# A written-out order for the first layer's attention stage, and memory outputs with queries on rows

## The diff under test

- The two lists and `merged` are replaced by an order written out for each chunk ("slot"). The rotary is cut in four units: `rc`, `rs` (the cosine and sine products), `rr` (the two sums) and `rk` (decayed keys), which serve chunk i + 2 in slot i. The squares become units of three heads (`sq`), done in the slot after their chunk. The scalings become a unit for each chunk (`w`); the groups of the square root are 0 to 2, 3 to 5, 6 and 7, and 8. Each slot holds two memory tiles; the two sample tiles are those of slot 4 and no longer the last.
- In `v` the probabilities are the weights and the memory values stream through (64 columns), so queries are on rows at once. The unit `u`, the copy to `mo_t` and the transpose back are gone. `o_ms` has two buffers.
- The tables have three semaphores instead of one, and each is waited for where it is used. The first loads are in another order: memory keys and memory queries ahead of the prompt's tables, the sample tables behind the loads of chunks 0 and 1.
- SP waits for the cosine and sine products, no longer for the sums, before it loads q and k two chunks on. The sample states are stored after chunk 6's outputs, apart from the prompt's.

```diff
-    norm_groups = [(0, 4), (4, 7), (7, N)]
...
+    norm_groups = [(0, 3), (3, 6), (6, 8), (8, N)]
+    tiles = [(2, x) if b == PT else (x, b) for b in chunks for x in range(2)]
...
+    def finishes(i):
+
+        units = [("n", j) for j, (_, end) in enumerate(norm_groups) if end == i]
+        for j, (start, end) in enumerate(norm_groups):
+            units += [("w", x) for x in range(start, end) if min(end + (x - start) // 2, N) == i]
         return units
...
+    def slot(i):
+        n, S = 2 * i, [("S", i, b) for b in range(batches_of(i))]
+        part = lambda x: S[len(S) * x // 4:len(S) * (x + 1) // 4] if len(S) > 1 else (S if x == 3 else [])
+        ahead, more = i + 1 < N, i + 2 < N
+        done = finishes(i)
+        units = [("i", i), ("t", n), ("sq", i - 1, 0), ("s", n + 1)]
+        units += [("rc", i + 2)] * more + part(0) + [("v", n), ("sq", i - 1, 1)] + done[:1]
+        units += [("q", i + 1), ("kk", i + 1)] * ahead + done[1:2] + part(1)
+        units += [("mq", i + 1)] * ahead + [("rs", i + 2)] * more + [("o", i)] + part(2) + [("t", n + 1)]
+        units += [("rr", i + 2)] * more + done[2:3] + [("s", n + 2)] * ahead + part(3) + [("v", n + 1)]
+        return units + [("rk", i + 2)] * more + done[3:]
+
+    order = [(x, i) for i in range(2) for x in ("rc", "rs", "rr", "rk")]
+    order[4:4] = [("mk", 0), ("mq", 0), ("q", 0), ("kk", 0), ("mk", 1), ("s", 0)]
+    for i in range(N):
+        order += slot(i)
+    order += [("sq", N - 1, 0), ("sq", N - 1, 1)] + finishes(N)
...
             load_qk(0)
-            for dst, src in ((kdec, tab_p["kdec"]), (qdec, tab_p["qdec"]), (dmask, tab_p["dmask"]),
-                             (sdec, tab_p["sdec"]), (kdec_s, tab_s["kdec"]), (qdec_s, tab_s["qdec"]),
-                             (dmask_s, tab_s["dmask"]), (sdec_s, tab_s["sdec"])):
-                sp.dma_start(dst[:], src).then_inc(tables_in, 16)
             sp.dma_start(mk[:], mem_k.rearrange("(m p) c -> p m c", p=P)).then_inc(mk_in, 16)
             load_mq(0)
+            for dst, src in ((kdec, tab_p["kdec"]), (qdec, tab_p["qdec"]), (dmask, tab_p["dmask"]),
+                             (sdec, tab_p["sdec"])):
+                sp.dma_start(dst[:], src).then_inc(tables_in, 16)
+            load_qk(1)
             load_v(0)
...
             for u in order:
-                if u[0] == "r" and u[1] + 2 < N:
-                    sp.wait_ge(rot_done, 2 * u[1] + 2)
+                if u[0] == "rs" and u[1] + 2 < N:
+                    sp.wait_ge(cos_done, u[1] + 1)
+                    sp.wait_ge(sin_done, u[1] + 1)
                     load_qk(u[1] + 2)
...
-                    for m in range(MT):
-                        for s in range(2):
-                            last = nc.tensor.matmul(g.ps[half_of(s), bank, 0:P],
-                                                    mv[:, m, c * P + s * DH:c * P + s * DH + DH], p_t[:, s, m],
+                    for s in range(2):
+                        for m in range(MT):
+                            last = nc.tensor.matmul(g.ps[:, bank, s * DH:s * DH + DH], p_t[:, s, m],
+                                                    mv[:, m, c * P + s * DH:c * P + s * DH + DH],
                                                     start=(m == 0), stop=(m == MT - 1))
...
-            def turn_out(u):
-                n = u[1]
-                wait_emptied(pe, ("v", n))
-                bank = take_bank(u)
-                nc.tensor.transpose(g.ps[:, bank, 0:P], mo_t[:], g.ident[:]).then_inc(filled(u), 1)
-
             pe.wait_ge(s_set, 4)
-            pe.wait_ge(tables_in, 16 * 14)
...
+            def squares(i, part):
+                R = rows_of(i)
                 act.wait_ge(o_copied, i + 1)
-                need(act, square_done, i)
-                for h in range(H_RET):
+                need(act, square_done, 2 * i + part - 1)
+                for h in range(part * 3, part * 3 + 3):
```

More of the change, by code:

```diff
@@ L844, in attend_a @@
-    tiles = [(c, b) for b in range(PT) for c in range(2)] + [(2, j) for j in range(DB // MB)]
-    N_T = 2 * PT
-    mem_s = lambda n: n >= N_T
+    norm_groups = [(0, 3), (3, 6), (6, 8), (8, N)]
+    tiles = [(2, x) if b == PT else (x, b) for b in chunks for x in range(2)]
+    mem_s = lambda n: tiles[n][0] == 2
     heads_of = lambda n: 1 if mem_s(n) else 2
     heads_before = [sum(heads_of(m) for m in range(n)) for n in range(len(tiles) + 1)]
[L850 to L860, removed]
-        return units
@@ L923, in attend_a @@
     cat_new = cat[PT][0:NS]
+    PI = chunks.index(PT)
+    norm_of = lambda x: next(j for j, (start, end) in enumerate(norm_groups) if start <= x < end)
     with nc.Block() as block:
@@ L991, in _, with store_states @@
             pool.wait_ge(qm_set, 1)
+            def store_states(dst, state):
+                for half in range(2):
+                    for c in range(3):
+                        pool.dma_start(dst[:, 2 * c + half].rearrange("b d e -> d b e"),
+                                       state[half * DK:half * DK + DK, :, c]).then_inc(s_stored.sem, 16)
             for u in order:
-                if u[0] == "mq" and u[1] == PT:
+                if u[0] == "mq" and u[1] == PI:
                     wait_emptied(pool, u)
-                    new = mq_t[:, PT % 2, :, 0:NS].rearrange("p c (b t) -> p c b t", b=DB)
+                    new = mq_t[:, PI % 2, :, 0:NS].rearrange("p c (b t) -> p c b t", b=DB)
                     for h in range(H_MEM):
@@ L1012, in _ @@
                                                ms_stored.sem, 16)
[L1013 to L1017 removed]
+                elif u[0] == "w":
+                    i = u[1]
+                    pool.wait_ge(r_done, i + 1)
+                    R = rows_of(i)
+                    pool.dma_start(cat[chunks[i]][0:R, 0:NV], zg[0:R, i]).then_inc(r_stored.sem, 16)
@@ L1018, in _ @@
                 elif u[0] == "S" and u[1] == N - 1:
                     wait_emptied(pool, u)
-                    for b in range(DB):
-                        wait_emptied(pool, ("S", chunks.index(PT), b))
-                    for half in range(2):
-                        for c in range(3):
-                            rows = slice(half * DK, half * DK + DK)
-                            pool.dma_start(ret_p[:, 2 * c + half].rearrange("b d e -> d b e"),
-                                           S[rows, PT % 2:PT % 2 + 1, c]).then_inc(s_stored.sem, 16)
-                            pool.dma_start(ret_s[:, 2 * c + half].rearrange("b d e -> d b e"),
-                                           S_new[rows, :, c]).then_inc(s_stored.sem, 16)
+                    store_states(ret_p, S[:, PT % 2:PT % 2 + 1])
+                elif u[0] == "o" and u[1] == PI + 2:
+                    for x in states_of(PI):
+                        wait_emptied(pool, x)
+                    store_states(ret_s, S_new)
@@ L1079, in outputs @@
                 pe.wait_ge(zv_in[i % 2], 16 * (i // 2) + 16)
-                if prompt(i):
+                if not prompt(i):
+                    pe.wait_ge(state_in_done, 16 * 6)
+                else:
                     before = prompt_before(i)
@@ L1266, in _ @@
                     center(u[1])
+                elif u[0] == "sq" and u[1] >= 0:
+                    squares(u[1], u[2])
                 elif u[0] == "n":
@@ L1396, in divide @@
                 if n > 0:
-                    wait_emptied(dve, ("u" if not mem_s(n - 1) else "v", n - 1))
+                    wait_emptied(dve, ("v", n - 1))
                 V.reciprocal(rsum[:, 0:h], sums[:, n % 2, 0:h]).then_inc(rsum_done, 1)
@@ L1401, in divide @@
                 if mem_s(n):
-                    need(dve, ms_stored, 16 * (n - N_T) * MB * H_MEM)
-                    V.tensor_scalar(o_ms[:], g.ps[:, bank_of(u), 0:N_MEM], rsum[:, 0:1], None, ALU.mult).then_inc(
-                        emptied(u), 1)
+                    V.tensor_scalar(o_ms[:, tiles[n][1]], g.ps[:, bank_of(u), 0:N_MEM], rsum[:, 0:1], None,
+                                    ALU.mult).then_inc(emptied(u), 1)
                     return
-                need(dve, mo_stored[n % 2], 16 * (n // 2))
+                need(dve, mo_stored[n % 2], 16 * sum(1 for m in range(n) if not mem_s(m) and m % 2 == n % 2))
                 V.tensor_tensor(mo[:, n % 2].rearrange("p (s d) -> p s d", s=2),
@@ L1422, in _ @@
                 elif u[0] == "n":
+                    norm(u[1])
+                elif u[0] == "w":
                     finish(u[1])
@@ L1425, in _ @@
                     row_max(u[1])
-                elif u[0] == "v" and not mem_s(u[1]):
-                    keep(u)
-                elif u[0] in ("u", "v"):
+                elif u[0] == "v":
                     divide(u)
```

136 lines of the change are left out of this document (64 added, 72 removed).

## The computation

```python
z = a @ w_in                                  # q, k: 6 heads x 64; v, g: 6 x 128; memory q: 4 x 64
q, k = rotary(q), rotary(k) * 64 ** -0.5
# retention, in chunks of 128 rows (or one of 8 for a sample), S carried from chunk to chunk
inner = (q @ k.T) * dmask
o = inner @ v + (q * qdec) @ S
S = sdec * S + (k * kdec).T @ v
r = silu(g) * head_norm(o)                    # per head: minus mean, over standard deviation
# memory attention, 256 memory rows, 4 heads
m = softmax(qm @ mk.T * 64 ** -0.5) @ mv
cat = concatenate([r, m])                     # times w_out in the next stage
```

## The kernel as it stood

| | us |
|---|---|
| runs shown | 3729.21, 3749.05, 3737.19; median 3737.19 |
| profiled execution | 3738.99, span of its instructions 3737.3 |
| TensorE busy | 3156.2 (84% of the span) |
| VectorE busy | 1344.4 (36%) |
| ScalarE busy | 1008.5 (27%) |
| the stage, first instruction of it to first of the next | 324.62 to 584.98 |
| mean granted clock of TensorE | 0.912 of full speed |

### Its profile

How to read it: one execution, slowest core, us unless ns; L and a number is a source line. 1 busy time by engine, 2 the same in 40 slices (tenths; PEclk the granted TensorE clock), 3 DMA queues, 4 the chain that set the end, 5 groups by cost and what they waited for, 6 DMA issues and landing times. The chain is left out here.

```text
span 3737.3 us, 49436 instructions
## 1 busy us (share of the span) xinstructions
PE 3156.2 (84%) x18449; PEld 2592.3 (69%) x18449; DVE 1344.4 (36%) x2379; ACT 1008.5 (27%) x2002; POOL 316.9 (8%) x717
## 2 busy tenths in 40 slices
PE   6995776799999699988775888888497999996994
PEld 4884545699999678767772444443287999995884
DVE  3211543444444323150112443443144444443223
ACT  4221332322222223151212333333132222222222
POOL 0010011010000000000000111112200100010000
PEclk9997677899999899989887999999798999997997
DMA  5215224311111254261109999999532111114354
GB/s 193 90 71 155 64 63 158 123 52 69 69 69 58 93 167 152 64 256 46 46 29 304 352 355 338 353 329 326 179 136 90 69 69 69 60 41 159 126 170 169
DMA packets 281838, 540.13 MB, mean 145 GB/s; under 512 B 32753, under 2 KB 160114, under 8 KB 271682
## 3 DMA queue, kind: packets, MB, share of 16 engines
q1 hardware_dynamic: 251874, 453.53, 35.5%
q0 software_dynamic: 24608, 65.45, 4.6%
q10 hardware_dynamic: 5184, 18.88, 1.2%
HBM read 450.92 MB, written 86.85 MB: 144 GB/s over the span
## 5 line engine op out<-in xcount | busy, mean ns | idle before, releaser
L1550 PE MATMUL ps<-a_lo,ffn_up_w_hi 128*128 128x364 f32 (+1 forms) x2112 | 467.8, 330 | 27.6 <-DVE ffn_up_w_lo L1510 27.6
L1550 PE MATMUL ps<-a_hi,ffn_up_w_hi 128*128 128x364 f32 (+1 forms) x2112 | 466.9, 329 | 0.0
L1550 PE MATMUL ps<-a_hi,ffn_up_w_lo 128*128 128x364 f32 (+1 forms) x2112 | 466.5, 329 | 0.0
L1550 PEld LDWEIGHTS ps<-a_lo,ffn_up_w_hi 128*128 128x128 f32 x2112 | 367.6, 188 | 28.4 <-DVE ffn_up_w_lo L1510 28.4
L1715 PE MATMUL ps<-ffn_down_w_hi,ffn_down_y_lo 128*128 128x512 f32 x792 | 312.6, 395 | 73.8 <-DVE ffn_down_w_lo L1690 73.7
L1550 PEld LDWEIGHTS ps<-a_hi,ffn_up_w_hi 128*128 128x128 f32 x2112 | 367.7, 188 | 0.0
L1550 PEld LDWEIGHTS ps<-a_hi,ffn_up_w_lo 128*128 128x128 f32 x2112 | 367.1, 188 | 0.0
L1495 ACT ACTIVATE ffn_up_up<-ps 128x364 f32<-128x364 f32 (+1 forms) x264 | 101.2, 457 | 834.5 <-PE ps L1550 834.5
L1716 PE MATMUL ps<-ffn_down_w_hi,ffn_down_y_hi 128*128 128x512 f32 x792 | 311.1, 393 | 0.0
L1717 PE MATMUL ps<-ffn_down_w_lo,ffn_down_y_hi 128*128 128x512 f32 x792 | 310.9, 393 | 0.0
L1528 DVE TENSOR_SCALAR ffn_up_cp<-ffn_up_up,ffn_up_tp 128x1024 f32<-128x1024 f32 x88 | 71.6, 814 | 575.7 <-ACT ffn_up_us L1497 575.7
(11 more groups left out here) (312 smaller groups left out, 4489.3 us busy)
## 6 DMA issues: line engine op xcount, KB each, us to landing
attend_b_kr<-in_cache_kt SPq DMA_DIRECT2D x256, 384.0 KB, 7.3
attend_b_vr<-in_cache_v SPq DMA_DIRECT2D x256, 384.0 KB, 9.6
ffn_down_yr<-y_t SPq DMA_DIRECT2D x36, 1408.0 KB, 6.6
ffn_up_raw<-in_w_up SPq DMA_DIRECT2D x44, 1024.0 KB, 4.7
y_t<-ffn_up_y POOLq DMA_DIRECT2D x44, 544.0 KB, 3.0
ffn_down_raw<-in_w_down SPq DMA_DIRECT2D x44, 512.0 KB, 6.4
attend_b_fg<-fg SPq DMA_DIRECT2D x32, 384.0 KB
z_a<-project_z POOLq DMA_DIRECT2D x45, 256.0 KB, 2.3
```

Of the source, the lines that this page charges most:

```text
L1550: last = nc.tensor.matmul(g.ps[:, 3 * x + j, 0:cn], w, m[:, k, c0:c0 + cn], start=(k == 0 and n == 0), stop=(k == KD - 1 and n == 2))
```

## On the chip

Run time went down by 1.5%.

| | before | after |
|---|---|---|
| median of four runs each | 3740.08 | 3681.07 us |
| lowest, highest | 3729.21, 3749.05 | 3675.80, 3683.42 |
| ratio, 95% interval | | 0.9845 (0.9819 to 0.9872) |
| profiled execution, its span | 3738.99, 3737.3 | 3681.63, 3680.0 |
| mean granted clock | 0.912 | 0.924 |

The change makes the program 59 us faster by the medians; 57.3 us by the two spans, of which 54.7 lie in the stage (it starts at 324.62 in both, and ends at 584.98 and 530.28). The remaining 2.6 us lie outside it, where nothing was edited; runs of one kernel differ by more than that.

The account below looks back on a forecast made before the run. The first layer's attention stage was taken as bound by hand-offs between engines; gains of 1.3 (head), 21.2 (slots) and 8.2 us (tail), 30.7 in all, gave 3708 us, own range 3694 to 3723, full range 3678 to 3734.

Parts of the forecast that it names:

- rival A: TensorE's clock stays high through the stage's slots: 61 us less, 3678; chance 0.13.
- The head: Stage start to chunk 1's score products: VectorE stands for chunk 2's late load, so only 1.3 us gained.
- rival D: Stage start: the early start pays if chunk 2's load lands promptly, 20 us more won; no chance of its own.
- The slots: Seven slots from chunk 1's to chunk 8's score products: 144.5 us against 165.75, 21.2 gained; plain slots 17.5 each.
- The walk: One plain slot summed from measured durations: 13.9 us at the high clock, 19.4 at the low.
- the thin piece around q, kk and mq: Sparse TensorE work within a slot, expected to let the clock fall before o; plain slots taken at 17.5 us.
- under 14 us: Sign against the prediction: plain slots of the stage taking less than this, or over 21 us.
- Behind i(8): After the last chunk's score products start: sample tiles no longer last, last norm ends it; 8.2 us gained.
- Product records of v: Eight products with probabilities as weights: about 1.15 us at the high clock, 2.0 at the low.
- ScalarE's 90 us down to under 50: Mark in the stage: ScalarE's waits for means and row maxima fall from 90 us to under 50.
- B: Rival: the new order gives back most of its gain, slots at the low clock; 3725 to 3739, chance 0.20.
- C: Rival: slower, as kk's bank hand-off locks memory and retention streams together; 3758 at 7.2 us per slot, chance 0.07.

Follow-up runs that it names:

- e_order_alone: The changed kernel with the old v and transpose back, and all tables and states awaited at the start; median 3691.02 us, ratio 0.9884 to before.
- e_all_late: The changed kernel with sample tables, states, first sample memory loads and gate loads issued behind later chunks' loads; median 3649.21 us, ratio 0.9775 to before.
- e_rot_lump: The changed kernel with the rotary's products and sums in one piece ahead of v's division; median 3687.02 us, ratio 0.9879 to before.
- e_old_v: The changed kernel with only the old v and transpose back, table waits left split; median 3692.83 us, ratio 0.9879 to before.
- e_fill: The changed kernel with four spare 128 x 128 TensorE products behind each q and each kk; median 3677.74 us, ratio 0.9836 to before.
- e_all_fill: The changed kernel with the start's unneeded loads issued late, plus four spare TensorE products behind each q and kk; median 3648.22 us, ratio 0.9767 to before.
- e_sample_last: The changed kernel with the two sample memory tiles in the last slot instead of slot 4; median 3682.19 us, ratio 0.9862 to before.
- e_zg_late: The changed kernel with the nine gate loads moved behind the loads of chunks 3 to 5; median 3664.94 us, ratio 0.9807 to before.

## Afterwards

### Why the prediction was right, and where its sizes were off

**The sign holds, and the mechanism as far as it was tested.** The order of the units is the main cause: e_order_alone carries 48.0 of the 54.7 us. That it works by taking long pieces from between a producer and its consumer is shown in part: putting back the squares and scalings, or the rotary, in one piece costs 18.3 and 7.6 us, and the sample tiles' old place 4.1. The rest of the 48.0 us was not taken apart. The new v is worth 7.9 us in the new order and 14.2 in the old one. The time, 3681, lies in the range and 27 us below the forecast of 3708. It is in the range only because rival A, with a chance of 0.13, was let in: the forecast's own range ended at 3694. By the two profiled stages the gain was 54.7 where the sum had 30.7. The missing 24.0 us are three terms, all off in the same direction.

**1. The head: 5.4 for 1.3.** The step held as written: VectorE idle ahead of chunk 2, released by its load, at 364.66 for a forecast of 366 to 367; i(1) at 377.25, just outside the 379 to 384 that were to show it. SP reached the load 2.4 us earlier than I let it (352.89 for 355.29), and VectorE went on 11.8 us later; from there to i(1) it was 12.6 us where I had 14.7. e_order_alone shows the rest: with i(0) 19.3 us later after the stage's start, i(1) comes 0.9 us sooner. e_all_late shows that my no-chance rival D named the right prize, 20 us (22.1), for an edit that this change does not make.

**2. The slots: 38.9 for 21.2, which is the step that failed in size.** "Which clock? ... I take the middle plus a little for hand-offs not seen: 17.5." The walk itself was good at the high clock: 13.9, measured 13.19, 13.19 and 13.63 (clock 1.00, 1.00, 0.96). Its low end, 19.4, wasn't met by any plain slot. Slot 6 came near its 20.5 (20.11), but by luck: 20.5 was a price between the levels, and the slot ran wholly at the low one. The four plain slots took 56.1 us for 70, so 13.9 of the 17.7 us missing here lie in the level taken. I expected the thin piece around q, kk and mq to let the clock fall before o. It did not in slots 1 and 2, where TensorE stood 2.6 of 13.19 us in all. It did in slot 1 of e_order_alone, with the transposes back in that piece: the products took 0.55 us ahead of it (380.68) and, at the low level, 1.06 for four of o's behind it (384.42; 0.62 in after). Three of the four plain slots are under 14 us, which the prediction had named as a sign that it is wrong; the sign was right about the level taken. Slots 3 and 4 (20.52 for 22.5, 30.10 for 31.5) and 6 give the other 3.8.

Rival A, the clock stays high, gave 3678, and its plain slots are what slots 1, 2 and 5 show; but slot 6 lay wholly at 0.50 and slot 3 at 0.67, so neither case is the whole. By the rows, its slots would sum to 117.1 us, against 126.8 measured: the truth lies between, nearer to A (forecast 144.5).

What lets a plain slot run at 1.00 is not shown. Slots 1 and 2 of e_rot_lump and e_old_v ran at about 0.70 and took 4.0 and 3.3 to 3.6 us more, a price that my walk, which only added waits, left out. It is not the price of the wait: slot 1 of e_all_late begins low and takes 2.9 us more with no wait at kk, and e_rot_lump's 1.5 us of wait comes in a slot that was low before it. An estimate from these two slots is that 2.9 of e_rot_lump's 4.0 us go with the level, and 1.1 with the wait.

One move of the level can be followed in the kernel after. TensorE ran high ahead of its stand of 24.96 us (the eight products of v took 1.10 us at 339.68) and came out of it low: from 366.08 to 374 it was busy 7.92 of 7.92 us at 0.50. From 374 to 376 the mean was 0.81, from 376 to 378 it was 1.00. The Trainium skill, "TensorE: Matmul & The Clock Gate", in its section on what is happening, has activity release the clock and idling take it back. The stand agrees with that. Slot 6 of after, busy 18.63 of 20.11 us at 0.50, does not; nor does the level of slot 1, at 0.79 in e_fill and at 1.00 in e_all_fill with the same spare products. What sets the level of a given slot stays open.

**3. Behind i(8): 10.4 for 8.2.** i(8) to the last store's issue took 18.0 us (521.55 + 0.55 less 504.06), 11.2 less than before; with the 2.9 us that the walk has for the landing that is 20.9, inside "20 to 24". From that issue to the next stage it took 8.2 us, and 7.3 before: 0.8 more, where the sum had 2.9 for 1.5. The store was one of zg, as said. e_sample_last shows the reason: with the sample tiles last, 9.9 of the 10.4 us are gone again. It also shows that this move is no pure gain: slot 4 pays 4.4 us for it. In after, the second sample tile's scores wait 2.97 us in slot 4 (to 428.08) for the second memory key load, issued at 422.26 and landed 5.7 us later; I priced 1.

**The other marks.** Product records of v, here at the high and at the low clock, were forecast at 1.15 and 2.0:

```profile
379.46 1.10 PE L1172 MATMUL ps<-attend_a_mv,attend_a_p_t 128*128 128x64 f32 x8
...
471.67 1.97 PE L1172 MATMUL ps<-attend_a_mv,attend_a_p_t 128*128 128x64 f32 x8
```

The old form has 0.66 at 389.36, so the eight are 0.44 us dearer at the high clock. The estimate made from the Trainium skill, "TensorE: Matmul & The Clock Gate", section LDWEIGHTS, was 0.4 us per tile; the direction and the difference agree, though a load's own record reads 192 ns in the median where its formula has 107. The new v is a dearer product that saves a round trip, as priced. "ScalarE's 90 us down to under 50" was wrong: 60.1 (48.9 and 11.2). The row maxima fell by 33.5 us, the wait for the means not at all, though the slots became shorter, so it was no good mark.

**The rivals.** B (low clock everywhere, gain given back) and C (slower through kk's bank) did not happen: TensorE's longest wait is indeed at kk, 30.0 us over five times, but 25.0 of it is the one at the late load. The prediction named that as a mark against itself without excepting slot 0; by the head's own working it had to be there. A few sums are off by less than 1 us and change no reading: A's terms give 60.3 us, not 61, and the walk of the tail 20.1 and 23.2, not 20.4 and 24. "The middle of B", the range's upper end, is 3732 in one place and 3734 in the other.

### What to carry to other kernels

In a stage bound by hand-offs, cut long pieces of the engine between producer and consumer, and look for what the first consumer of the next load waits for: loads with far due times issued ahead of it (here the gates, sample tables and states, 26 us of stage) take back what an earlier start wins. Where TensorE has small gaps, work out a slot at both clock levels and give each a chance, rather than take the middle: here one list of units took 13.19 us or 16.09, with the level in which it began.

### What the runs showed of the hardware that was not expected

- A slot of the same instructions repeats to 0.01 us at the high clock: 13.19 and 13.19 in after, 13.18 and 13.19 in e_zg_late, 13.19 in e_all_late. Nearly the same products (90 records for 89) ran in 20.11 us at 0.50 in the same execution.
- Spare TensorE work went with a lower clock in two slots (1.00 to 0.79) and a higher one in two others (0.50 and 0.70 to 0.73 and 1.00) of e_fill. In e_all_fill, slots 1 and 2 with the same spare work ran at 1.00 (13.48 us each).
- Between 350 and 360 of after, the 16 DMA engines were busy throughout, moving 394 GB/s; the two loads of a chunk's q and k issued then (384 KB each) landed 9.9 us later in the median. The issue groups of that stretch (KB each, median us to landing):

```profile
DMA packets 2142, 3.94 MB, mean 394 GB/s; under 512 B 127, under 2 KB 1151, under 8 KB 2142
...
attend_a_zg<-z_a SPq DMA_DIRECT2D x6, 384.0 KB, 9.7
attend_a_zq<-z_a SPq DMA_DIRECT2D x2, 384.0 KB, 9.9
```
